# A two-layer hybrid kernel: decay factors, a zero state and token tiles in another order

## The chip, the cores and the metric

One core of a Trainium2 chip. The metric is the device time of one execution in microseconds, lower is better. Engines are called by name: TensorE (PE; PEld for its weight loads), VectorE (DVE), ScalarE (ACT), GpSimd (POOL), SyncE (SP), which only issues DMA here.

## What is computed

512 tokens of width 1024 pass two layers, all in float32. Each layer is a mixer (an even one with RWKV-7 and HGRN2, an odd one with the gated delta rule and mLSTM) and a mixture of 32 experts, two per token, with a norm before each. Cut to what the change touches:

```python
# gated delta rule, chunk by chunk, state s starts at zero
v_new = u_c - w_c @ s
o = qd @ s + a_c @ v_new
s = s * gl + kd.T @ v_new            # not needed after the last chunk

# mLSTM, weights of key s for query t (t >= s)
d_log = bc[t] - bc[s] + igc[s]
d_w = exp(d_log - m_t)               # the decay factors
sc = (q @ k.T) * d_w
h = (inter_w * (q @ c) + sc @ v) / max(abs(den), exp(-m_t))

# end of the expert stages and the final norm
x = x + gate1 * y1 + gate2 * y2      # the two experts of a token
out = x * rsqrt(mean(x * x) + eps) * g
```

## The kernel before

The tokens lie in four tiles of 128 (`NT` = 4), features in eight groups of 128 (`KD` = 8). The program is a sequence of blocks; in a block each engine has its own instruction list, engines order themselves by semaphores, and a block ends when all engines are through. Order of the blocks: even layer, `moe` 0, odd layer, `moe` 1. Each `moe` streams the weights of 32 experts (3 MB each) through a ring of five places and ends in an object of class `Onward`, which fetches each tile's two expert results by DMA (SyncE's and ScalarE's queues, one result each, `fetched` and `fetched_too`), adds them to `h` on VectorE (`add`, L2072), squares and roots on ScalarE (`root`, L2088), inverts on VectorE.

`ToOdd` (L2104) follows `moe` 0. ScalarE scales a tile (`scale`), TensorE turns it into PSUM by 8 transposes (`turn`, L2136), ScalarE takes the low half (`take_low`, L2161, 4 activations), VectorE the high half (L2178), and TensorE multiplies the tile with mLSTM's value weights (`values`, L2144, 16 instructions, two per product in float32). The list on TensorE is turn 0, values 0, turn 1, values 1 and so on, and values of a tile waits for both takes.

`odd_project` (L2301) makes all projections of the odd layer, decay sums and the triangular systems. `delta_chunks` (L2594) completes the inverse, turns values and keys, then runs four chunks of 128 tokens for four heads of 128. Per chunk TensorE makes `ks` (state times keys, L2671), the state's part of the output (L2677), `vn` (L2681), `ds` (the state update, L2686), and the rest of the output (L2690); VectorE makes the right-hand side (L2742) and the state (four operations, L2746); ScalarE copies `vn` and the output out of PSUM (helper at L2701). The state is set to zero at the start (L2724). GpSimd has no work in this block.

`mlstm` (L2750) then has no state: it forms all weights between 128-token tiles j <= i at once, 16 pairs of (head, j), each 128 keys by 512 - 128 j queries. Per pair: VectorE subtracts the key's sum from the row of queries (L2847) into one of four buffers, ScalarE takes the exponential (L2825), VectorE masks the first 128 columns (`causal`, L2872), TensorE makes the product of keys and queries into one of four banks (L2794), VectorE multiplies both and writes the weights (L2873). VectorE runs two pairs ahead with the subtraction (`lag`). When all 16 are written TensorE makes `NUM`, weights times values (L2805), ScalarE copies it (L2830), VectorE divides (L2880 to L2883) and normalises, TensorE begins the output projection (L1348) and a last block ends it; that block also issues the first expert loads of `moe` 1 (`first_experts`, L1504).

`ToEnd` (L2194) follows `moe` 1: after add, root and inverse of a tile, ScalarE scales the first three tiles (L2101), GpSimd multiplies them with the gain (L2217), VectorE does both for the last tile in one operation (L2240), behind a wait for GpSimd's three, and SyncE stores each tile (L2210).

## Time and profile before

| | us |
|---|---|
| median of 3 runs | 1438.99 |
| lowest, highest | 1438.01, 1447.69 |
| the profiled execution | 1439.11 |
| its span in the trace | 1437.3 |
| mean granted TensorE clock | 0.945 of full |
| busy over the span: TensorE | 1201.1 (84%) |
| VectorE, ScalarE, GpSimd | 520.5, 303.9, 149.4 |

Times in the trace count from the span's start. The profiled execution's own time is the span and 1.8 us around it. A row of the timeline gives start and length of a run of like instructions (`x8` is eight of them), and in brackets how long the engine sat idle before and what released it. Matmul instructions are pipelined, so a run's length includes the tail of its last one. The granted clock is a share of 2.4 GHz; 0.50 is 1.2 GHz.

### The profile page before, as it was taken

To read this page: it belongs to the slowest core of one execution; us is meant where nothing else is said; L and a number is where in the kernel's file an instruction comes from. 1 tells how busy PE (TensorE), PEld (TensorE's weight loads), DVE (VectorE), ACT (ScalarE), POOL (GpSimd) and SP (SyncE) were. 2 spreads that over 40 slices of the span, in tenths; PEclk is the share of its full clock that TensorE was granted. 3 is DMA by queue.
4 is the path that set the end of the run, shared out by engine and by line. 5 is a ranking of instruction groups with operands and counts; after the bars stand their busy time and mean duration, and the time that the engine had idled before them with its cause. 6 is when DMAs were issued, how large, how long until landed. Compare 5 with 4: busy or idle time off the path is not lost. (4 is left out here: it accounts for less than half of the span.)

```text
span 1437.3 us, 21695 instructions
## 1 busy us (share of the span) xinstructions
PE 1201.1 (84%) x9086; PEld 745.1 (52%) x9086; DVE 520.5 (36%) x1084; ACT 303.9 (21%) x567; POOL 149.4 (10%) x208
## 2 busy tenths in 40 slices
PE   5999999997994897777579999999789569877770
PEld 3445444897553775555334444546555357645450
DVE  2267731357416321111133341762551452111114
ACT  2252112315213200000033125311311230000002
POOL 0000000000003122121200000000000032211212
PEclk9999999997996999999989999999999779999995
DMA  4203230003265699999841131030308359999994
GB/s 163 100 19 118 82 107 15 2 2 119 69 287 203 237 416 414 416 416 416 335 138 58 59 117 59 6 88 10 118 0 343 123 196 405 415 415 416 415 388 183
DMA packets 98899, 283.44 MB, mean 197 GB/s; under 512 B 36249, under 2 KB 37392, under 8 KB 82418
## 3 DMA queue, kind: packets, MB, share of 16 engines
q1 hardware_dynamic: 89522, 261.05, 47.0%
q0 software_dynamic: 7552, 16.80, 3.2%
q10 hardware_dynamic: 1728, 4.21, 0.7%
q8 instruction: 72, 1.18, 0.3%
q14 instruction: 25, 0.20, 0.0%
HBM read 264.98 MB, written 25.43 MB: 202 GB/s over the span
## 5 line engine op out<-in xcount | busy, mean ns | idle before, releaser
L1936 PE MATMUL psum<-ring,work 128*64 128x128 f32 x3328 | 208.5, 280 | 69.8 <-issue 54.7
L1936 PEld LDWEIGHTS psum<-ring,work 128*64 128x64 f32 x3328 | 188.0, 140 | 113.8 <-issue 86.3
L2401 PE MATMUL psum<-ring,work 128*128 128x512 f32 x448 | 192.8, 592 | 0.0
L496 PE MATMUL psum<-ring,work 128*128 128x512 f32 x416 | 179.4, 593 | 1.6 <-PEq L257 1.0
L2401 PEld LDWEIGHTS psum<-ring,work 128*128 128x128 f32 x448 | 85.1, 190 | 106.6 <-issue 106.6
L496 PEld LDWEIGHTS psum<-ring,work 128*128 128x128 f32 x416 | 78.9, 190 | 100.5 <-issue 99.7
L2000 ACT ACTIVATE work<-psum 128x128 f32<-128x128 f32 x62 | 17.2, 277 | 415.1 <-PE psum L1936 415.1
L1946 PE MATMUL psum<-ring,work 128*64 128x512 f32 x416 | 98.3, 593 | 2.7 <-DVE work L2018 2.7
L1378 PE MATMUL psum<-work 128*128 128x512 f32 x192 | 85.2, 593 | 3.5 <-PEq L1093 1.8
L1894 POOL DMA_INDIRECT moe_y_rows<-work,moe_dest x62 | 61.0, 984 | 163.8 <-DVE work L2029 163.8
L2029 DVE COPY work<-psum 128x512 f32<-128x512 f32 x62 | 42.9, 691 | 90.5 <-PE psum L1946 90.5
L2018 DVE COPY work<-psum 128x128 f32<-128x128 f32 x64 | 18.6, 291 | 153.7 <-PE psum L1941 153.7
L2015 DVE TENSOR_TENSOR work<-work,psum 128x128 f32<-128x128 f32 x64 | 18.4, 287 | 136.0 <-PE psum L1936 136.0
L1936 PE MATMUL psum<-work 128*64 128x128 f32 x768 | 48.4, 280 | 14.8 <-issue 13.0
L1908 POOL COPY work<-work 128x512 f32 x62 | 37.8, 610 | 204.8 <-PE psum L1936 179.0
L1378 PEld LDWEIGHTS psum<-work 128*128 128x128 f32 x192 | 35.2, 190 | 42.2 <-issue 42.2
L1936 PEld LDWEIGHTS psum<-work 128*64 128x64 f32 x768 | 43.3, 140 | 25.9 <-issue 21.2
L1946 PEld LDWEIGHTS psum<-ring,work 128*64 128x64 f32 x416 | 28.2, 137 | 32.8 <-issue 32.8
L1616 POOL IOTA work<- 128x32 int32 x2 | 0.3, 154 | 385.0 <-POOLq L144 385.0
L1668 PE MATMUL psum<-ident,work 128*128 128x128 f32 x128 | 23.5, 358 | 17.9 <-DMA work<-moe_x_rows,moe_x_from 14.3
L1426 DVE TENSOR_TENSOR h<-h,psum 128x512 f32<-128x512 f32 x16 | 11.0, 688 | 72.0 <-PE psum L1378 71.8
L2144 PE MATMUL psum<-work,ring 128*128 128x512 f32 x64 | 31.4, 649 | 3.0 <-ACT ring L2161 3.0
(538 smaller groups left out, 1475.3 us busy)
## 6 DMA issues: line engine op xcount, KB each, us to landing
ring<-in_moe_w_gate SPq DMA_DIRECT2D x52, 1024.0 KB, 23.7
ring<-in_moe_w_up SPq DMA_DIRECT2D x52, 1024.0 KB, 23.2
ring<-in_moe_w_down SPq DMA_DIRECT2D x52, 1024.0 KB, 23.4
work<-in_od_w_in SPq DMA_DIRECT2D x8, 2048.0 KB, 7.9
work<-in_ev_w_in SPq DMA_DIRECT2D x7, 2048.0 KB, 8.1
work<-in_moe_w_gate SPq DMA_DIRECT2D x12, 1024.0 KB, 24.0
work<-in_moe_w_up SPq DMA_DIRECT2D x12, 1024.0 KB, 23.8
work<-in_moe_w_down SPq DMA_DIRECT2D x12, 1024.0 KB, 24.0
```

Source lines behind the costliest of these rows:

```text
L496: last = nc.tensor.matmul(bank, w[:, k, P * jj:P * jj + P], m.hT[:, k, :], start=(k == 0), stop=(k == KD - 1))
L1378: last = nc.tensor.matmul(b.bank[4 + i if n else i % 2][:, :], y(k)[:, P * i:P * i + P], w[:, n, k, :], start=(k == 0), stop=(k == KD - 1))
L1668: last = nc.tensor.transpose(b.bank[2 + (2 * n + half) % 6][:, P * q:P * q + P], staged[n].rearrange("p (q k) -> p k q", k=KD)[:, 4 * half ...
L1894: return nc.gpsimd.indirect_dma_start(rows, bass.IndirectOffsetOnAxis(to, 0), result, None, bounds_check=2 * Y_TOP - 1, oob_is_err=False)
L1908: nc.gpsimd.tensor_copy(xw[e % 2], xs[:, :, bass.ds(at, WIN)]).then_inc(xw_ready, 1)
L1936: last = nc.tensor.matmul(bank[WIN * f:WIN * f + WIN, 0:P], x[:, k, :], w[:, k, P * f:P * f + P], start=(k == 0), stop=(k == KD - 1))
L1946: made = nc.tensor.matmul(in_y[WIN * half:WIN * half + WIN, :], hid_T[:, f, :], w_down[s][:, f, 512 * half:512 * half + 512], start=(f == ...
L2015: nc.vector.tensor_tensor(hid[:, :], silu, in_up[:, 0:P], ALU.mult).then_inc(ready, 1)
L2018: nc.vector.tensor_copy(hid_T[:, :, :], in_turned[:, 0:P].rearrange("p (f s) -> p f s", f=2)).then_inc(ready, 1)
L2029: nc.vector.tensor_copy(y[e % Y_BUFS], in_y).then_inc(y_ready, 1)
L2144: last = nc.tensor.matmul(b.bank[4 + i], m.hT[:, k, P * i:P * i + P], m.w[:, 0, k, :], start=(k == 0), stop=(k == KD - 1))
L2401: last = nc.tensor.matmul(bank, w[:, k, P * j:P * j + P], m.hT[:, k, :], start=(k == 0), stop=(k == KD - 1))
```

## The change

In the hand-over the turn of the next tile stands between the two halves of a tile's values, and from the second tile on both results are waited for together, on one semaphore. In the tail GpSimd and ScalarE's scaling are gone; VectorE makes each tile's final product in one operation, in its list behind the adds of the next tile. In the delta rule, chunk 0 leaves out the products with the zero state and its right-hand side, its state is a plain copy, and the last chunk makes no state update. Between the chunks each of the four chunks now also makes the decay factors of one mLSTM head: subtraction on VectorE, exponential on ScalarE, mask on GpSimd, written where the weights will stand. In mLSTM only the final multiplication is left on VectorE, in place, behind a wait for GpSimd's mask (`d_masked`). The diff, cut to its core:

```diff
--- before.py
+++ after.py
@@ -2064,8 +2064,8 @@
         self.waste = b.ring[:, 20480:20480 + D]
-        self.fetched_too = [b.sem(f"{tag}_fetched_too{i}") for i in range(NT)]
         self.fetched = [b.sem(f"{tag}_fetched{i}") for i in range(NT)]
+        self.fetched_too = [b.sem(f"{tag}_fetched_too")] + self.fetched[1:]
         self.added, self.squared, self.rooted, self.known, self.scaled = (
@@ -2073,9 +2073,10 @@
         if which == 0:
-            dve.wait_ge(self.fetched[i], 16)
+            dve.wait_ge(self.fetched[i], 32 if i else 16)
         else:
-            dve.wait_ge(self.fetched_too[i], 16)
+            if i == 0:
+                dve.wait_ge(self.fetched_too[0], 16)
             dve.wait_ge(self.added, 2 * i + 1)
@@ -2137,20 +2138,21 @@
 
-        def values(i):
-            for k in range(KD):
-                if k % 4 == 0:
-                    pe.wait_ge(self.high_taken if k else self.low_taken, i + 1)
+        def values(i, first):
+            pe.wait_ge(self.high_taken if first else self.low_taken, i + 1)
+            for k in range(first, first + KD // 2):
                 last = nc.tensor.matmul(b.bank[4 + i], m.hT[:, k, P * i:P * i + P], m.w[:, 0, k, :],
                                         start=(k == 0), stop=(k == KD - 1))
-            last.then_inc(self.mv_made, 1)
+            if first:
+                last.then_inc(self.mv_made, 1)
 
         turn(0)
         pe.wait_ge(w_in, 16)
         for i in range(NT):
-            if i:
-                turn(i)
-            values(i)
+            values(i, 0)
+            if i < NT - 1:
+                turn(i + 1)
+            values(i, KD // 2)
 
@@ -2211,10 +2213,7 @@
     def pool(self, pool):
-        pool.wait_ge(self.gain_in, 16)
-        for i in range(NT - 1):
-            pool.wait_ge(self.scaled, i + 1)
-            self.b.nc.gpsimd.tensor_tensor(self.y[:, i, :], self.y[:, i, :], self.gain, ALU.mult).then_inc(self.ready, 1)
+        pass
 
@@ -2223,22 +2222,24 @@
             self.root(act, i)
-            if i < NT - 1:
-                self.scale(act, i, self.y[:, i, :])
 
     def vector(self, dve, gate1, gate2):
+
+        def normed(i):
+            dve.wait_ge(self.known, i + 1)
+            self.b.nc.vector.scalar_tensor_tensor(self.y[:, i, :], self.b.h[:, i, :], self.b.rstd[:, i:i + 1], self.gain,
+                                                  ALU.mult, ALU.mult).then_inc(self.ready, 1)
+
+        dve.wait_ge(self.gain_in, 16)
         for i in range(NT):
             self.add(dve, i, 0, gate1)
             if i:
                 self.invert(dve, i - 1)
             self.add(dve, i, 1, gate2)
+            if i:
+                normed(i - 1)
         self.invert(dve, NT - 1)
-        dve.wait_ge(self.known, NT)
-        dve.wait_ge(self.gain_in, 16)
-        i = NT - 1
-        dve.wait_ge(self.ready, NT - 1)
-        self.b.nc.vector.scalar_tensor_tensor(self.y[:, i, :], self.b.h[:, i, :], self.b.rstd[:, i:i + 1], self.gain,
-                                              ALU.mult, ALU.mult).then_inc(self.ready, 1)
+        normed(NT - 1)
 
@@ -2591,6 +2592,19 @@
 
+PAIRS = [(h, j) for h in range(NH) for j in range(NT)]
+PAIR_AT = {pair: sum(NT - j for _, j in PAIRS[:n]) for n, pair in enumerate(PAIRS)}
+
+
+def ml_weights(m, h, j, i, width=1):
+
+    first = P * (PAIR_AT[h, j] + i - j)
+    if h < 3:
+        return m.QKx[:, :, :].rearrange("p a t -> p (a t)")[:, first:first + P * width]
+    first -= P * PAIR_AT[3, 0]
+    return flat(m.KB)[:, first:first + P * width]
+
+
 def delta_chunks(b, m):
...
@@ -2666,30 +2681,41 @@
                 in_ks, in_vn, in_ds, in_o = b.bank[0], b.bank[2], b.bank[6], b.bank[4 + c % 2]
-                pe.wait_ge(state, c + 1)
+                if c == 0:
+                    pe.wait_ge(x128_out, 2)
+                else:
+                    pe.wait_ge(state, c)
+                    for h in range(NH):
+                        last = nc.tensor.matmul(in_ks[:, P * h:P * h + P], m.KW[:, h, tok], S[:, P * h:P * h + P],
+                                                start=True, stop=True)
+                    last.then_inc(ks_made, 1)
+                    if c >= 2:
+                        pe.wait_ge(o_taken, c - 1)
+                    for h in range(NH):
+                        nc.tensor.matmul(in_o[:, P * h:P * h + P], m.QG[:, h, tok], S[:, P * h:P * h + P], start=(h == 0),
+                                         stop=False, skip_group_check=True)
+                    pe.wait_ge(rhs_ready, c)
                 for h in range(NH):
-                    last = nc.tensor.matmul(in_ks[:, P * h:P * h + P], m.KW[:, h, tok], S[:, P * h:P * h + P], start=True, stop=True)
-                last.then_inc(ks_made, 1)
-                pe.wait_ge(x128_out, 2)
-                if c >= 2:
-                    pe.wait_ge(o_taken, c - 1)
-                for h in range(NH):
-                    nc.tensor.matmul(in_o[:, P * h:P * h + P], m.QG[:, h, tok], S[:, P * h:P * h + P], start=(h == 0), stop=False,
-                                     skip_group_check=True)
-                pe.wait_ge(rhs_ready, c + 1)
-                for h in range(NH):
-                    last = nc.tensor.matmul(in_vn[:, P * h:P * h + P], XT[:, NH * c + h, :], RHS[:, P * h:P * h + P],
-                                            start=True, stop=True)
+                    last = nc.tensor.matmul(in_vn[:, P * h:P * h + P], XT[:, NH * c + h, :],
+                                            RHS[:, P * h:P * h + P] if c else VBt[:, 0, P * h:P * h + P], start=True, stop=True)
                 last.then_inc(vn_made, 1)
                 pe.wait_ge(vn_ready, c + 1)
+                if c < NT - 1:
+                    for h in range(NH):
+                        last = nc.tensor.matmul(in_ds[:, P * h:P * h + P], KDt[:, c, P * h:P * h + P], VN[:, P * h:P * h + P],
+                                                start=True, stop=True)
+                    last.then_inc(ds_made, 1)
                 for h in range(NH):
-                    last = nc.tensor.matmul(in_ds[:, P * h:P * h + P], KDt[:, c, P * h:P * h + P], VN[:, P * h:P * h + P],
-                                            start=True, stop=True)
-                last.then_inc(ds_made, 1)
-                for h in range(NH):
-                    last = nc.tensor.matmul(in_o[:, P * h:P * h + P], AT[:, NH * c + h, :], VN[:, P * h:P * h + P], start=False, stop=True,
-                                            skip_group_check=True)
+                    last = nc.tensor.matmul(in_o[:, P * h:P * h + P], AT[:, NH * c + h, :], VN[:, P * h:P * h + P],
+                                            start=(c == 0 and h == 0), stop=True, skip_group_check=True)
                 last.then_inc(o_made, 1)
+
+        @block.gpsimd
+        def _(pool):
+            for n, (h, j) in enumerate(PAIRS):
+                pool.wait_ge(d_exp, n + 1)
+                t = ml_weights(m, h, j, j)
+                nc.gpsimd.tensor_tensor(t, t, b.causal[:, :], ALU.mult).then_inc(d_masked, 1)
 
@@ -2714,6 +2740,10 @@
                 copy(VN, b.bank[2]).then_inc(vn_ready, 1)
+                for j in range(NT):
+                    act.wait_ge(d_in, NT * c + j + 1)
+                    t = ml_weights(m, c, j, j, NT - j)
+                    nc.scalar.activation(t, t, ACT.Exp, scale=-1.0).then_inc(d_exp, 1)
                 act.wait_ge(o_made, c + 1)
@@ -2721,7 +2751,6 @@
             V = nc.vector
-            V.memset(S, 0.0).then_inc(state, 1)
             dve.wait_ge(p5_made, 1)
@@ -2738,13 +2767,22 @@
             for c in range(NT):
-                dve.wait_ge(ks_made, c + 1)
-                V.tensor_tensor(RHS, b.bank[0], VBt[:, c, :], ALU.add).then_inc(rhs_ready, 1)
-                dve.wait_ge(ds_made, c + 1)
-                for h in range(NH):
-                    s = S[:, P * h:P * h + P]
-                    last = V.scalar_tensor_tensor(s, s, m.gl[:, h, c:c + 1], b.bank[6][:, P * h:P * h + P], ALU.mult, ALU.add)
-                last.then_inc(state, 1)
+                if c:
+                    dve.wait_ge(ks_made, c)
+                    V.tensor_tensor(RHS, b.bank[0], VBt[:, c, :], ALU.add).then_inc(rhs_ready, 1)
+                for j in range(NT):
+                    V.tensor_scalar(ml_weights(m, c, j, j, NT - j), m.GB[:, c, P * j:T],
+                                    m.cols[:, j, FGATE + c:FGATE + c + 1], 0.0, ALU.subtract, ALU.max).then_inc(d_in, 1)
+                if c < NT - 1:
+                    dve.wait_ge(ds_made, c + 1)
+                    if c == 0:
+                        last = V.tensor_copy(S, b.bank[6])
+                    else:
+                        for h in range(NH):
+                            s = S[:, P * h:P * h + P]
+                            last = V.scalar_tensor_tensor(s, s, m.gl[:, h, c:c + 1], b.bank[6][:, P * h:P * h + P],
+                                                          ALU.mult, ALU.add)
+                    last.then_inc(state, 1)
 
@@ -2755,28 +2793,12 @@
     w_out = d["od_w_out"][0].rearrange("(k p) n -> p k n", p=P)
-    at, n = {}, 0
-    for h in range(NH):
-        for j in range(NT):
-            at[h, j] = n
-            n += NT - j
-    SC = m.QKx[:, :, :].rearrange("p a t -> p (a t)")
-    SC2 = flat(m.KB)
-
-    def weights(h, j, i, width=1):
-
-        if h < 3:
-            return SC[:, P * (at[h, j] + i - j):P * (at[h, j] + i - j + width)]
-        return SC2[:, P * (at[h, j] - 30 + i - j):P * (at[h, j] - 30 + i - j + width)]
-
-    D_ = flat(m.KW)
     NUM = m.hT[:, :, :].rearrange("p k t -> p (k t)")[:, 0:NT * NH * (HD + 1)].rearrange("p (c h v) -> p c h v", c=NT, h=NH)
     Ht = m.QG[:, :, :]
     den = m.stat[:, 0:16].rearrange("p (c h) -> p c h", c=NT)
     m.YC, m.YD = m.GM, m.V
-    pairs = [(h, j) for h in range(NH) for j in range(NT)]
     with nc.Block() as block:
-        s_made, s_taken, d_in, d_exp, n_made, n_taken = (b.sem(f"ml_{x}") for x in ("s", "s_taken", "d_in", "d_exp", "n", "n_taken"))
+        s_made, s_taken, d_masked, n_made, n_taken = (b.sem(f"ml_{x}") for x in ("s", "s_taken", "d_masked", "n", "n_taken"))
         squared, var_in, var_out, normed, turned, turned_taken, h_ready = (
...
@@ -2819,10 +2841,6 @@
                                  ACT.Square).then_inc(squared, 1)
-            for n, (h, j) in enumerate(pairs):
-                act.wait_ge(d_in, n + 1)
-                t = D_[:, 512 * (n % 4):512 * (n % 4) + T - P * j]
-                nc.scalar.activation(t, t, ACT.Exp, scale=-1.0).then_inc(d_exp, 1)
             act.wait_ge(var_in, 1)
@@ -2838,15 +2856,6 @@
             V = nc.vector
-            lag = 2
-
-            def exponent(n):
-                h, j = pairs[n]
-                if n >= 4:
-                    dve.wait_ge(s_taken, n - 3)
-                V.tensor_scalar(D_[:, 512 * (n % 4):512 * (n % 4) + T - P * j], m.GB[:, h, P * j:T],
-                                m.cols[:, j, FGATE + h:FGATE + h + 1], 0.0, ALU.subtract, ALU.max).then_inc(d_in, 1)
-
             def mean_square(i, squares):
@@ -2861,17 +2870,11 @@
 
-            for n in range(lag):
-                exponent(n)
-            for n, (h, j) in enumerate(pairs):
-                if n + lag < 16:
-                    exponent(n + lag)
-                dve.wait_ge(d_exp, n + 1)
+            for n, (h, j) in enumerate(PAIRS):
+                dve.wait_ge(d_masked, n + 1)
                 dve.wait_ge(s_made, n + 1)
-                t = D_[:, 512 * (n % 4):512 * (n % 4) + T - P * j]
-                link(V.tensor_tensor(t[:, 0:P], t[:, 0:P], b.causal[:, :], ALU.mult))
-                V.scalar_tensor_tensor(weights(h, j, j, NT - j), b.bank[n % 4][:, 0:T - P * j], HD ** -0.5, t,
-                                       ALU.mult, ALU.mult).then_inc(s_taken, 1)
+                t = ml_weights(m, h, j, j, NT - j)
+                V.scalar_tensor_tensor(t, b.bank[n % 4][:, 0:T - P * j], HD ** -0.5, t, ALU.mult, ALU.mult).then_inc(s_taken, 1)
             dve.wait_ge(squared, 1)
```

## Rows read from the trace of the kernel before

**Rows 1.** The page, 40 equal slices of the span: share of DMA time in tenths.
```profile
DMA  4203230003265699999841131030308359999994
```

**Rows 2.** The chain that ended last, in order of time: start, us, what.
```profile
1420.77 6.57 POOL ring L2217 x2
...
1432.23 1.29 DVE ring L2240
```

**Rows 3.** TensorE's timeline from 760: start, us, engine, line, operation.
```profile
770.29 110.03 PE L2401 MATMUL psum<-ring,work 128*128 128x512 f32 x256
```

**Rows 4.** The timeline of the hand-over, one tile.
```profile
738.28 7.13 PE L2144 MATMUL psum<-work,ring 128*128 128x512 f32 x16 [0.78 <-ACT ring L2161]
...
745.25 1.06 PE L2136 MATMUL psum<-ident,ring 128*128 128x128 f32 x8
...
745.89 1.14 ACT L2161 ACTIVATE ring<-psum,par 128x128 f32<-128x128 f32 x4 [4.96 <-PE psum L2136]
...
747.09 7.13 PE L2144 MATMUL psum<-work,ring 128*128 128x512 f32 x16 [0.78 <-ACT ring L2161]
```

**Rows 5.** The timeline of the tail, VectorE's adds.
```profile
1415.05 4.01 DVE L2080 SCALAR_TENSOR_TENSOR h<-ring,moe_gate,h 128x1024 f32<-128x1024 f32 x3 [8.31 <-DMA ring<-moe_y_rows]
...
1422.26 6.16 DVE L2080 SCALAR_TENSOR_TENSOR h<-ring,moe_gate,h 128x1024 f32<-128x1024 f32 x2
```

**Rows 6.** The timeline of the delta rule's chunks and the step into mLSTM.
```profile
1000.70 0.59 ACT L2701 ACTIVATE work<-psum 64x512 f32<-64x512 f32 x1 [0.34 <-PE psum L2662]
...
1002.53 1.16 PE L2681 MATMUL psum<-work 128*128 128x128 f32 x8
...
1004.38 1.16 PE L2686 MATMUL psum<-work,ring 128*128 128x128 f32 x8 [0.69 <-ACT work L2701]
...
1005.58 1.12 DVE L2746 SCALAR_TENSOR_TENSOR work<-work,psum 128x128 f32<-128x128 f32 x4 [3.10 <-PE psum L2686]
...
1006.75 1.16 PE L2671 MATMUL psum<-work,ring 128*128 128x128 f32 x8 [0.32 <-DVE work L2746]
...
1012.91 1.16 PE L2671 MATMUL psum<-work,ring 128*128 128x128 f32 x8 [0.32 <-DVE work L2746]
...
1024.94 0.60 ACT L2701 ACTIVATE ring<-psum 128x512 f32<-128x512 f32 x1 [2.14 <-PE psum L2690]
...
1025.85 2.40 PE L2794 MATMUL psum<-ring 128*128 128x512 f32 x8 [0.94 <-PEq L2609]
```

**Rows 7.** Groups by line and shape, 1025.7 to 1045.2: count, busy us, mean ns, idle before.
```profile
L2825 ACT ACTIVATE ring<-ring 128x512 f32<-128x512 f32 x4 | 2.5, 629 | 2.6 <-DVE ring L2847 2.6
...
L2873 DVE SCALAR_TENSOR_TENSOR ring<-psum,ring 128x512 f32<-128x512 f32 x3 | 2.1, 691 | 0.1
L2847 DVE TENSOR_SCALAR ring<-work 128x512 f32<-128x512 f32 x4 | 1.9, 478 | 0.7 <-PEq L2609 0.7
...
L2825 ACT ACT_TABLE_LOAD x1 | 1.3, 1283 | 0.0
```

**Rows 8.** Lines 2217 and 2080 alone: shortest, median, longest ns.
```profile
L2217 POOL TENSOR_TENSOR ring<-ring,work x3: 2349/3272/3322, 1420.8 to 1429.7; 128x1024 f32<-128x1024 f32 x3
...
L2080 DVE SCALAR_TENSOR_TENSOR h<-ring,moe_gate,h x8: 1278/1284/3368, 1415.1 to 1428.5; 128x1024 f32<-128x1024 f32 x8
```

**Rows 9.** The timeline, TensorE's first value products of mLSTM.
```profile
1045.18 0.94 PE L2805 MATMUL psum<-work,ring 128*128 128x129 f32 x6 [2.86 <-DVE work L2873]
...
1049.30 2.48 PE L2805 MATMUL psum<-work,ring 128*128 128x129 f32 x18
...
1055.86 1.91 PE L2812 MATMUL psum<-ident,ring 128*128 128x128 f32 x16
```

**Rows 10.** Stretches: us, busy (count) of PE, PEld, DVE, ACT, POOL, granted clock, DMA.
```profile
1025.80:1031.00 5.20, 2.61 (x9) 1.65 (x10) 2.33 (x7) 4.58 (x6) 0.00 (x0) 1.00 0.77 260
...
1038.00:1045.10 7.10, 3.33 (x10) 1.24 (x9) 6.82 (x22) 3.88 (x7) 0.00 (x0) 1.00 0.06 20
1045.10:1050.00 4.90, 4.82 (x28) 4.82 (x29) 4.55 (x5) 1.43 (x5) 0.00 (x0) 0.65 0.00 0
```

## What I predict, and how it is worked out

> **What bounds the kernel now.** I read the page first: its slices show long stretches in which the DMA engines are full (both expert stages), and between them a stretch with few transfers, the odd layer [rows 1]. Every edit lies outside the expert stages: in the hand-over from the first expert stage to the odd layer, in the odd layer's delta-rule and mLSTM blocks, and in the tail behind the last expert stage. So three questions decide: what ends last in each of these places, does a time saved there travel to the end, and is anything in the way. The chain that ended last shows the tail: at the end it runs through two GpSimd multiplications and one last VectorE operation, no TensorE [rows 2]. For the other places I read the timelines, since their chain isn't in the page's one.
>
> Does it travel? Behind the hand-over, TensorE runs the projections of the odd layer with no gap, 110 us in one piece [rows 3], up to the block of the delta rule; a hand-over that ends earlier starts this piece earlier. Its loads never made TensorE wait, and all but the first two are released by TensorE's own progress, so they move with it. Behind the odd layer the first expert loads of the next stage are issued by a block that starts when the odd layer ends, so the full-DMA stretch moves with it. I take all savings as passed on in full.
>
> **Part 1, the hand-over to the odd layer (L2124 to L2157).** Before: turn a tile (8 instructions), wait until ScalarE has taken it, then 16 matmul instructions of values. The values of one tile begin at 738.28, the next turn at 745.25, ScalarE's copy of it at 745.89 for 1.14 us, the next values at 747.09: a period of 8.81 us [rows 4], and the one after is alike. So 16 wide instructions take 745.25 - 738.28 = 6.97, or 0.43 us each; the turn itself issues in about 0.90 (1.06 less the tail of its last). 8.81 - 6.97 - 0.90 = 0.94 us per tile is waiting for ScalarE. With the next tile turned between the two halves of the values ahead, the copy lies under the second half, 8 x 0.43 = 3.5 us against 1.14 us. Three tiles are so treated: 3 x 0.94 = 2.8 us. Is the next tile scaled by then? ScalarE is idle for long before each copy, and its order (root, take, scale) only needs a turn that now comes earlier, so yes. VectorE's adds from the second tile on wait for both results at once; the adds waited for a transfer only once, before the first [rows 5] (the tail shows the same code), so that costs nothing, at most the 0.3 us by which an add could have started early. Bounds of the part: 2.3 (0.78 idle shown three times) to 2.9.
>
> **Part 2, the delta rule (L2665 to L2747).** Chunk 0 in before: products with a zero state start the chunk; the `vn` product starts at 1002.53, the update product, behind ScalarE's copy, 1.85 us later at 1004.38, the next chunk's first product at 1006.75 [rows 6]. Now `vn` waits only for ScalarE's copy, the one that starts at 1000.70 and takes 0.59: it starts at 1001.34, 1.19 us earlier. The update product follows at 1001.34 + 1.85 = 1003.19, and TensorE goes on to the output product. The first state is one copy of 128x512 (0.69 us, as L2873 at that width [rows 7]) in place of four updates that end 1.12 us after their start; it ends near 1005.1, and the next chunk begins when TensorE is free, 1003.19 + 1.94 = 1005.13 against 1006.75: 1.62 us saved. Chunks 1 and 2 keep their period, 6.16 us (1006.75 to 1012.91 [rows 6] and on, three alike). Chunk 3 has no update product, so its output product starts 0.99 earlier.
>
> Added to the chunks: 4 subtractions on VectorE, 4 exponentials on ScalarE, 4 masks on GpSimd. VectorE: 0.48 + 0.41 + 0.34 + 0.28 = 1.5 us per chunk (the widest in [rows 7]), placed behind the right-hand side, where it idles 3.1 us before each update [rows 6]: hidden; those of chunk 0 run before the chunk starts. Without that cover they would cost 1.5 us a chunk. ScalarE: 0.63 + 0.52 + 0.41 + 0.31, less overlap, 1.7 us, and a table load of 1.28 in chunk 0 alone [rows 7]. What queues behind them is the copy of the output, and behind that the `vn` copy of the next chunk. In chunk 0 the exponentials end near 1006.1, the output copy near 1006.7, the next `vn` copy is due at 1008.3 (0.65 before the update product at 1004.38 + 6.16 - 1.62); hidden. In chunk 3 nothing follows: the `vn` copy ends at 1021.2 (1004.38 + 3 x 6.16 - 1.62), exponentials near 1022.9, output copy at 1023.5, against 1025.54 (1024.94 + 0.60). So the block ends 2.0 to 2.1 us earlier; I take 2.1. The last mask ends near 1023.2.
>
> GpSimd's mask of 128x128 has no row. The nearest is its 1024-wide multiplication, 2.35 to 3.32 us [rows 8]; an eighth of it is 0.29 us, the whole 3.3 us is the far bound. Four masks come per 6.16 us, so up to 1.5 us each stays hidden. I take 0.3 to 0.4, near the eighth, since the other engines' rows fall nearly with width. The Trainium skill ("GPSIMD Engine Reference", Engine selection) says that GpSimd is about 2x slower than VectorE on elementwise work with two inputs and should not get it; L2217's 2.35 us against VectorE's 1.29 us at the same width agrees, and it would change the sum only if masks were on the path.
>
> Can a mask slow VectorE? In the tail two adds took 6.16 us together while GpSimd multiplied, against 1.28 each otherwise [rows 5, 8]: 3.6 us were lost over two multiplications, mostly theirs. An eighth of the worst, (3.37 - 1.28)/8 = 0.26 us per mask met, times 12 masks in three chunks with an update, is 3.1 us at most; 0 is the other bound. I take 0: the slowed adds read two arrays of SBUF, while the state update and the right-hand side read PSUM for one of theirs. The Trainium skill ("SBUF — State Buffer", Who interferes with whom) says that VectorE contends with GpSimd when it has two SBUF inputs or uses its two-port mode, and not otherwise; the slowed adds agree. By it the sum stays as it is, and by the pessimistic row it would be 3.1 us less.
>
> **Part 3, mLSTM's weights (L2812 to L2874).** Before: from the first product at 1025.85 to the first `NUM` product at 1045.18, 19.33 us [rows 6, 9]. VectorE carries it: subtraction, mask, product for each of 16 pairs, all in one queue with ScalarE's round trip, and the first waits for the table. Now only the final product is left on VectorE, widths 0.69 + 0.56 + 0.42 + 0.29 = 1.96 us per head at most (the widest in [rows 7]). TensorE's four pairs of a head are the `x8` of 2.40 us, 2.2 without its tail [rows 6]. With four banks the two overlap, TensorE is the longer: 4 x 2.2 + 0.2 (tail) + 0.3 (last product) = 9.1 to 9.2. Saved: 19.33 - 9.15 = 10.2 us (bounds 9.5 and 10.4).
>
> Then the clock. At 1045.1 to 1050 the granted clock was 0.65 (part of it at the lower level, 1.2 GHz), and 1.00 before; TensorE had been busy 3.33 of the 7.1 us before [rows 10]. The first 24 `NUM` instructions took 4.12 us (1045.18 to 1049.30 [rows 9]), the other 56 took 6.56 (to 1055.86), or 0.117 each; 24 at that pace are 2.8. With a dense product stage ahead (about 8.8 of 9.2 us busy) I expect no fall: 1.3 us saved. Bounds 0 and 1.3. The later steps (output gate, output projection) keep their lengths.
>
> **Part 4, the tail (L2213 to L2241).** Before: adds from 1415.05, the last operation 1432.23 to 1433.52, queued behind GpSimd's third multiplication [rows 2, 5]. Now VectorE does 8 adds and 4 final operations, 12 x 1.29 = 15.5, with four inversions and short semaphore gaps about 16.4 us: it ends at 1431.5. ScalarE's square and root of the last tile (1.55 us) lie under the third final operation, all but 0.4 of it, which is counted. 2.0 us saved; the store behind it is alone, where two ran together at the end in before, worth a few tenths I don't count. Bounds 1.3 and 2.3.
>
> **Sum.** 2.8 + 2.1 + 10.2 + 1.3 + 2.0 = 18.4 us. The profiled execution took 1439.1 us (span 1437.3, and 1.8 around it), the median of the runs is 1439.0, so one base serves both: 1439.1 - 18.4 = 1420.7 us.
>
> **Rivals.** (a) The clock falls all the same at the `NUM` products: 1.3 less, 1422.0. For it: there is still a small gap there; against: TensorE is dense ahead. 0.13. (b) Masks block the state updates: 3.1 less, 1423.8; 0.09. (c) The clock falls in the wait between the two blocks (1.4 us idle now, 0.94 before) and the product stage runs at the low level, 8.8 us longer, clock gain gone: 1430.8. Against: with 2.61 us busy of 5.2, the stretch from 1025.8 to 1031 still had 1.00 [rows 10]. 0.06. (d) Products and TensorE go in lockstep: 4 x (2.2 + 1.96) = 16.6 us, gain 2.7 in place of 10.2: 1428.2. Against: four banks. 0.04. (e) Turning amid the values gains nothing, because the scaled tile is late: 1423.5. 0.04. (f) Slower than before: GpSimd's masks form a chain of 16 that ends the block. It starts near 1005; it decides above (1023.2 - 1005)/16 = 1.1 us each, and eats the whole gain at (18.2 + 18.4)/16 = 2.3 us each. At 3.3 us each it ends at 1058: 1455. Only if a 128-wide mask costs as much as a 1024-wide one: 0.02. The forecast has 0.62.
>
> **How the numbers follow.** About 1% (14.4 us, below 1424.7) is what a measurement of this kernel can tell from no change. Forecast, (a), (b) and (e) lie below it, together 0.88; their errors and a median of few runs may push some over, so 0.83 faster. (c), (d) and that spill: 0.14 within 1%. (f) and the unforeseen: 0.03 slower. Range: low end, all upper bounds with the store's tenths and one or two us of run spread, 1416.5; high end, past (b) with lower bounds of the rest, 1426; it leaves out (c), (d), (f).
>
> **What would show it.** Part 1: TensorE's period per tile 7.9 us and no idle before L2144's second halves. Part 2: `vn` of chunk 0 straight behind the last 64-row copy; chunk period still 6.16 (longer means (b) or ScalarE late); masks near 0.3 us. Part 3: the product stage 9.2 us long, VectorE waiting for TensorE, granted clock 1.00 at the first `NUM` products. Part 4: adds of 1.29 us all along, last operation 2 us earlier. It is wrong if the expert stage takes up what is saved before it, if masks exceed 1.1 us, or if the clock falls inside the product stage.

## The result, and the profile after

The changed kernel's median is 1422.74 us (4 runs, 1421.45 to 1427.69), the kernel before took 1443.22 us in the runs beside it (4 runs, 1438.01 to 1447.69). The ratio is 0.9886 [0.985, 0.9922]: 1.1% faster, between 0.8% and 1.5%. It is not the quotient of these two medians, which is 0.9858 and lies in the same interval. The forecast was 1420.7 from 1439.1, 1.28% less, which lies in it too. The prediction gave 0.83 to a gain of more than about 1%; that line also lies inside the interval, so it isn't settled whether the gain passes it. The two profiled executions are 1439.11 and 1421.66 us (spans 1437.3 and 1420.0), so the profile has 17.3 us to account for, against 18.4 forecast.

The page of the changed kernel, the slices in tenths (compare [rows 1] for DMA):
```profile
PE   5999999997894898677769999999889479877771
PEclk9999999998996999999979999999999769999996
DMA  4203241003184699999951122021119359999994
```
To the width of a slice (36 us) the full-DMA stretches of the expert stages are as long as before; they start earlier. Where the 17.3 us came from, stage by stage, both kernels' profiled executions:

| stage | before | after | saved | forecast |
|---|---|---|---|---|
| up to the first values product (unchanged code) | | | 1.1 | 0 |
| first values product to the next block | 36.79 | 33.51 | 3.3 | 2.8 |
| delta rule (with 0.22 gained just ahead of it) | 25.15 | 25.90 | -0.5 | 2.1 |
| mLSTM's products, to the first `NUM` | 19.33 | 9.84 | 9.5 | 10.2 |
| `NUM` | 10.68 | 9.28 | 1.4 | 1.3 |
| output projection | 19.10 | 18.95 | 0.15 | 0 |
| tail, first add to last operation | 18.47 | 16.04 | 2.4 | 2.0 |

The delta rule is counted from ScalarE's last 64-row copy to mLSTM's first product. Hand-over, TensorE's timeline after (answers to [rows 3, 4]):
```profile
725.45 6.47 PE L2144 MATMUL psum<-work,ring 128*128 128x512 f32 x8 [0.66 <-ACT ring L2163]
731.76 1.06 PE L2137 MATMUL psum<-ident,ring 128*128 128x128 f32 x8
732.65 7.03 PE L2144 MATMUL psum<-work,ring 128*128 128x512 f32 x16
739.52 1.05 PE L2137 MATMUL psum<-ident,ring 128*128 128x128 f32 x8
740.41 7.03 PE L2144 MATMUL psum<-work,ring 128*128 128x512 f32 x16
747.28 1.06 PE L2137 MATMUL psum<-ident,ring 128*128 128x128 f32 x8
748.17 10.46 PE L2144 MATMUL psum<-work,ring 128*128 128x512 f32 x24
...
765.90 110.03 PE L2402 MATMUL psum<-ring,work 128*128 128x512 f32 x256
```
No bracket stands behind any later row: the copies lie under the second halves. The period is 739.52 - 731.76 = 7.76 us where it was 8.81, so 1.05 us less for each of three tiles. The first half takes 6.47 us for 8 instructions, 0.81 each where later ones take 0.43: the granted clock was 0.55 from 725.45 to 731.76, and 0.50 over the first values of before (726.56 to 732.00). The piece of 110.03 us has its old length and starts 4.39 us earlier.

The delta rule's first chunk, timeline after, TensorE, ScalarE and GpSimd (answers to [rows 6]):
```profile
996.09 0.59 ACT L2727 ACTIVATE work<-psum 64x512 f32<-64x512 f32 x1 [0.34 <-PE psum L2677]
996.83 1.59 PE L2699 MATMUL psum<-ring,work 128*128 128x128 f32 x8 [0.77 <-ACT work L2727]
998.46 0.60 ACT L2727 ACTIVATE work<-psum 128x512 f32<-128x512 f32 x1 [1.77 <-PE psum L2699]
999.07 1.28 ACT L2746 ACT_TABLE_LOAD   x1
999.11 2.07 PE L2705 MATMUL psum<-work,ring 128*128 128x128 f32 x8 [0.69 <-ACT work L2727]
1000.37 1.55 ACT L2746 ACTIVATE ring<-ring 128x512 f32<-128x512 f32 x4
1000.97 1.91 PE L2709 MATMUL psum<-work,ring 128*128 128x128 f32 x8
1001.08 1.69 POOL L2718 TENSOR_TENSOR ring<-ring,causal 128x128 f32<-128x128 f32 x4 [42.95 <-ACT ring L2746]
1002.68 1.76 PE L2689 MATMUL psum<-work,ring 128*128 128x128 f32 x8
...
1009.44 1.16 PE L2689 MATMUL psum<-work,ring 128*128 128x128 f32 x8 [0.32 <-DVE work L2783]
...
1015.60 1.16 PE L2689 MATMUL psum<-work,ring 128*128 128x128 f32 x8 [0.32 <-DVE work L2783]
```
`vn` does start straight behind the last 64-row copy, as forecast. But the same eight instructions that take 1.16 us at 1009.44 take 1.59, 2.07, 1.91 and 1.76 us in chunk 0. The stretches of it, columns as in [rows 10], show what slowed them:
```profile
995.00:997.00 2.00, 1.23 (x20) 1.12 (x18) 0.32 (x2) 1.18 (x2) 0.00 (x0) 1.00 0.00 0
997.00:999.00 2.00, 1.42 (x8) 1.12 (x7) 0.00 (x0) 0.54 (x1) 0.00 (x0) 0.58 0.00 0
999.00:1001.00 2.00, 1.89 (x9) 1.90 (x10) 0.00 (x0) 1.97 (x4) 0.00 (x0) 0.50 0.03 8
1001.00:1003.00 2.00, 2.00 (x11) 2.00 (x11) 0.69 (x1) 0.99 (x4) 1.69 (x4) 0.50 0.00 0
```
The granted clock fell to its lower level (0.50, 1.2 GHz) and stayed there until about 1004. The fall came within `vn` (1.59 us long, not 1.13), so behind the wait of 0.77 us ahead of it and before the one of 0.69. TensorE was busy for 1.23 of the 2.00 us up to 997: the waits for ScalarE's copies stand open now. In the kernel before, which gets there 4.61 us later, the products with the zero state began at 1000.59, straight behind those that ScalarE's copies wait for, and the clock was 1.00. Its stretch over them:
```profile
1001.00:1003.00 2.00, 2.00 (x19) 1.92 (x18) 0.69 (x1) 0.29 (x1) 0.00 (x0) 1.00 0.03 8
```

mLSTM's products, timeline after:
```profile
1021.99 8.87 PE L2816 MATMUL psum<-ring 128*128 128x512 f32 x32 [1.44 <-PEq L2623]
...
1029.67 0.69 DVE L2877 SCALAR_TENSOR_TENSOR work<-psum,work 128x512 f32<-128x512 f32 x1 [0.42 <-PE psum L2816]
1030.68 1.08 DVE L2877 SCALAR_TENSOR_TENSOR work<-psum,work 128x384 f32<-128x384 f32 x3 [0.32 <-PE psum L2816]
1031.83 0.94 PE L2827 MATMUL psum<-work,ring 128*128 128x129 f32 x6 [0.96 <-DVE work L2877]
```
TensorE is the longer, as forecast, and VectorE waits for it. Behind TensorE's last product, however, three of VectorE's products are still to do (1.08 us), not one. The clock was 1.00 over the `NUM` products that follow. The tail, VectorE alone, and its two groups (answers to [rows 2, 5, 8]):
```profile
1400.18 2.67 DVE L2081 SCALAR_TENSOR_TENSOR h<-ring,moe_gate,h 128x1024 f32<-128x1024 f32 x2 [8.45 <-DMA ring<-moe_y_rows]
1403.16 1.29 DVE L2081 SCALAR_TENSOR_TENSOR h<-ring,moe_gate,h 128x1024 f32<-128x1024 f32 x1 [0.31 <-DMA ring<-moe_y_rows]
...
1414.94 1.28 DVE L2230 SCALAR_TENSOR_TENSOR ring<-h,rstd,work 128x1024 f32<-128x1024 f32 x1
```
```profile
L2081 DVE SCALAR_TENSOR_TENSOR h<-ring,moe_gate,h 128x1024 f32<-128x1024 f32 x8 | 10.3, 1284 | 8.9 <-DMA ring<-moe_y_rows 8.8
L2230 DVE SCALAR_TENSOR_TENSOR ring<-h,rstd,work 128x1024 f32<-128x1024 f32 x4 | 5.1, 1280 | 0.0
```
All twelve take 1.28 us. The wait for both results of a tile cost 0.31 us once, the bound given for it.

### The profile page after: what moved, and what is told of

Its sections match the earlier page's. It is cut to its first block and busy times, and to the rows that moved or that the text cites. A ratio compares the mean times of both kernels' runs of the same rounds, so it can differ in the third digit from the quotient of the medians.

```text
span 1420.0 us, 21626 instructions
## 1 busy us (share of the span) xinstructions
PE 1190.9 (84%) x9062; PEld 738.9 (52%) x9062; DVE 513.4 (36%) x1062; ACT 298.4 (21%) x564; POOL 147.5 (10%) x221
## 3 DMA queue, kind: packets, MB, share of 16 engines
HBM read 264.98 MB, written 25.43 MB: 205 GB/s over the span
## 5 line engine op out<-in xcount | busy, mean ns | idle before, releaser
L1378 PE MATMUL psum<-work 128*128 128x512 f32 x192 | 85.2, 593 | 3.5 <-PEq L2800 1.8
L2015 DVE TENSOR_TENSOR work<-work,psum 128x128 f32<-128x128 f32 x64 | 18.4, 288 | 135.7 <-PE psum L1936 135.7
L1378 PEld LDWEIGHTS psum<-work 128*128 128x128 f32 x192 | 35.2, 190 | 42.2 <-issue 42.2
L1348 PE MATMUL psum<-work 128*128 128x512 f32 x64 | 29.4, 620 | 3.0 <-DVE work L2891 2.5
```

The source lines that it names most:

```text
L1348: b.nc.tensor.matmul(b.bank[4 + i][:, :], y(k)[:, P * i:P * i + P], w[:, 1, k, :], start=(k == 0), stop=False)
L1378: last = nc.tensor.matmul(b.bank[4 + i if n else i % 2][:, :], y(k)[:, P * i:P * i + P], w[:, n, k, :], start=(k == 0), stop=(k == KD - 1))
L2015: nc.vector.tensor_tensor(hid[:, :], silu, in_up[:, 0:P], ALU.mult).then_inc(ready, 1)
```

## The experiments

All later runs were on one chip. The gaps between versions of the changed kernel are small beside the spread of one kernel's executions (before: 1432.23 to 1448.44 over the 25 beside a1 to a4), so the stages of the profiled executions carry most of the reading. In the table lengths are in us; "chunk 0" says whether the clock fell there.

| run | the time, us (runs) | hand-over | delta rule | chunk 0 | products | `NUM` |
|---|---|---|---|---|---|---|
| before | 1439.11 (profiled) | 36.79 | 25.15 | no | 19.33 | 10.68 |
| after | 1421.66 (profiled) | 33.51 | 25.90 | fell | 9.84 | 9.28 |
| a1 | 1426.5 (10) | 33.41 | 24.76 | no | 11.16 | 9.28 |
| a2 | 1425.87 (4) | 33.51 | 23.14 | no | 9.83 | 9.28 |
| a3 | 1439.19 (10) | 36.90 | 22.70 | no | 19.30 | 10.67 |
| a4 | 1434.43 (10) | 36.52 | 25.15 | no | 9.46 | 9.28 |
| b1 | 1425.91 (1) | 33.61 | 25.90 | fell | 9.83 | 9.28 |
| b2 | 1426.37 (1) | 33.34 | 25.89 | fell | 9.84 | 9.28 |
| b3 | 1422.21 (1) | 33.36 | 25.89 | fell | 9.84 | 9.28 |
| b4 | 1425.61 (4) | 30.72 | 23.13 | no | 9.83 | 9.28 |
| c1 | 1419.14 (1) | 36.83 | 23.19 | no | 9.84 | 9.28 |
| c2 | 1418.7 (6) | 30.72 | 23.14 | no | 9.83 | 9.28 |
| c3 | 1424.74 (6) | 33.40 | 23.19 | no | 9.84 | 9.28 |
| c4 | 1440.3 (1) | 32.29 | 22.70 | no | 19.36 | 11.79 |
| d1 | 1420.38 (1) | 33.56 | 26.55 | fell | 9.83 | 9.28 |
| d2 | 1428.57 (1) | 35.28 | 25.73 | fell | 9.84 | 9.28 |
| d3 | 1435.97 (1) | 33.68 | 25.43 | fell | 19.31 | 10.68 |
| d4 | 1430.98 (1) | 32.30 | 23.12 | no | 9.84 | 9.28 |

### One part at a time

**a1**: the changed kernel with chunk 0's old work back (products with the zero state, its right-hand side, the state's four operations); only the last update stays out.
```diff
-                if c == 0:
-                    pe.wait_ge(x128_out, 2)
-                else:
-                    pe.wait_ge(state, c)
+                pe.wait_ge(state, c + 1)
...
+                pe.wait_ge(x128_out, 2)
...
+            V.memset(S, 0.0).then_inc(state, 1)
```


> The changed kernel with chunk 0 of the delta rule undone: the products with the zero state, the right-hand side and the four state operations are back; the last update stays left out. Measure: from the start of ScalarE's last 64-row copy to mLSTM's first product (25.15 us before, 25.90 changed). Theory (quiet TensorE lowers the clock): these products kept TensorE busy, the granted clock stays 1.00 from 997 to 1004 where the changed kernel had 0.50, and the stretch takes 24.6 to 24.8, 1.2 us less than changed. Rival (the new work of the other engines, or the earlier start, lowers it): the clock falls to 0.50 all the same and the stretch takes 26.5 or more.

Ratio 0.992 [0.9889, 0.9951]. The clock stayed at 1.00 in chunk 0, and the block took 24.76 us, 1.1 less than the changed kernel's 25.90 though it does more work. But the fall came one stage later, over mLSTM's products, which took 11.16 in place of 9.84; the stretch, columns as before:
```profile
1025.00:1030.00 5.00, 4.83 (x11) 2.68 (x12) 1.86 (x4) 3.19 (x2) 0.00 (x0) 0.66 0.77 245
```
So in this execution the fall was put off, not avoided: 24.76 + 11.16 is 35.92, against 25.90 + 9.84 = 35.74.

**a2**: the changed kernel with spare 128x128 products, three ahead of `vn` and three behind it, into a bank that chunk 0 doesn't use. They only fill TensorE's two waits.
```diff
+def fill(b, bank, count):
+    for _ in range(count):
+        b.nc.tensor.matmul(bank[:, 0:P], b.ident[:, :], b.ones[:, :], start=True, stop=True)
...
                 if c == 0:
+                    fill(b, b.bank[0], 3)
                     pe.wait_ge(x128_out, 2)
...
                 last.then_inc(vn_made, 1)
+                if c == 0:
+                    fill(b, b.bank[0], 3)
```


> The changed kernel with 3 spare products of 128x128 into an unused bank before chunk 0's vn product and 3 behind it, in the two waits. Theory (quiet TensorE): clock 1.00 throughout, and the gain that was predicted appears: the stretch takes 23.0 to 23.3 us, 2.7 less than changed, 1420 us in all or a little less. Rival (other engines or the start): clock 0.50 again, stretch 25.9 or more. Second rival (the fall is chance, in some executions only): the executions of this and of the changed kernel differ by as much among themselves.

TensorE's timeline in a2:
```profile
1005.24 0.94 PE L2611 MATMUL psum<-ones,ident 128*128 128x128 f32 x6
1006.01 1.14 PE L2706 MATMUL psum<-ring,work 128*128 128x128 f32 x8
1006.99 0.83 PE L2611 MATMUL psum<-ones,ident 128*128 128x128 f32 x6
1007.84 1.16 PE L2714 MATMUL psum<-work,ring 128*128 128x128 f32 x8
```
The spare products end before the real ones could begin, every length is the full-clock one, and the block takes 23.14 us: 2.76 less than in the changed kernel and 2.01 less than before, the 2.1 forecast. The whole kernel's median was 1425.87 (ratio 0.9879 [0.9816, 0.9943]): 1420 or less was expected, and 2.8 us is not to be seen in four runs.

**a3**: the kernel before, with only the zero products and the last update left out.

> The kernel before with the zero state's products and the last update left out and nothing else changed. Theory (quiet TensorE): the clock falls to 0.50 in chunk 0 also without decay factors and with the old hand-over; the stretch takes about 25.3 us against 25.15 before, so no gain in all (within 1 us). Rival (new work of ScalarE, VectorE and GpSimd lowers it or delays it): clock 1.00 and 22.4 to 22.6 us, 2.6 us gained.

Ratio 0.9984 [0.9955, 1.0012], no difference to be measured. My expectation of a fall was refuted: the clock was 1.00 and the block took 22.70. The stage became 2.45 us shorter, and `NUM` kept its old fall (10.67).

**a4**: the kernel before, with only the decay factors moved into the chunks (and the shared semaphore of the two fetches).

> The kernel before with the decay factors made in the delta rule's chunks and nothing else (but for the shared semaphore of the fetches). Chunks keep 6.16 us and the stretch its 25.15 (hidden work) with the clock at 1.00; from mLSTM's first product to the first NUM product 9.8 us in place of 19.33, the 80 NUM instructions 9.3 in place of 10.7 with clock 1.00: 10.9 us gained in all, 1428 on a run whose before is 1439. A rival by which masks or exponentials cost time in the chunks would show a period above 6.16.

Ratio 0.9943 [0.9909, 0.9977]. The delta rule keeps 25.15: the added work is hidden, in full. The products took 9.46 (9.8 expected) and `NUM` 9.28. So 9.87 + 1.40 = 11.3 us of the gain in stages are this part's; the ratio shows 0.57%, 8 us, and its interval ends at 0.91%, 13 us. The median, 1434.43 us, is above the 1428 expected.

### The tail, and what GpSimd does to VectorE there

**b1** puts three multiplications of 128x1024 that nobody needs on GpSimd into the changed tail, **b2** three memsets of the same size.
```diff
     def pool(self, pool):
-        pass
+        for i in range(NT - 1):
+            pool.wait_ge(self.known, i + 1)
+            self.b.nc.gpsimd.tensor_tensor(self.b.work[:, 8192 + D * i:8192 + D * i + D], self.b.work[:, 4096:4096 + D], self.gain, ALU.mult)
```
and in b2 the last line is
```diff
+            self.b.nc.gpsimd.memset(self.b.work[:, 8192 + D * i:8192 + D * i + D], 0.0)
```


> The changed kernel with three multiplications of 128x1024 on GpSimd back in the tail, each started by a tile's inversion as before, but into unused places that nobody waits for: their work without their order. Theory (GpSimd's reads block VectorE's operations with two SBUF inputs): one of VectorE's adds or final operations per multiplication takes 2.5 to 3.4 us in place of 1.28, and the last of them ends 4 to 6 us later than in the changed kernel (16.0 us after the first add). Rival (the adds before were slowed by stores or by the order of waits): all stay at 1.28 and the tail at 16.0. Its delta rule is that of the changed kernel: by the theory that quiet TensorE lowers the clock, chunk 0 has 0.50 again and 25.9 us; if it is chance, 23.2.

> As the run before, with three memsets of 128x1024 on GpSimd in place of the multiplications: GpSimd writes and reads nothing. Theory (only GpSimd's reads block): VectorE's operations stay at 1.28 us and the tail at 16.0. Rival (any GpSimd work blocks): 2.2 us for those that meet one (1.28 + 0.95). The delta rule as in the changed kernel, again 25.9 or 23.2 us.

One tile of b1 in the timeline, VectorE and GpSimd, and then one of b2:
```profile
1408.67 1.29 DVE L2081 SCALAR_TENSOR_TENSOR h<-ring,moe_gate,h 128x1024 f32<-128x1024 f32 x1
1408.78 3.38 POOL L2218 TENSOR_TENSOR work<-work 128x1024 f32<-128x1024 f32 x1 [2.43 <-DVE rstd L2087]
...
1409.87 3.38 DVE L2232 SCALAR_TENSOR_TENSOR ring<-h,rstd,work 128x1024 f32<-128x1024 f32 x1
```
```profile
1409.09 1.28 DVE L2081 SCALAR_TENSOR_TENSOR h<-ring,moe_gate,h 128x1024 f32<-128x1024 f32 x1
1409.19 0.95 POOL L2218 MEMSET work<- 128x1024 f32 x1 [10.43 <-DVE rstd L2087]
1410.30 1.28 DVE L2232 SCALAR_TENSOR_TENSOR ring<-h,rstd,work 128x1024 f32<-128x1024 f32 x1
```
In b1 the add, which began first, keeps its 1.29 us and the multiplication stretches to 3.38 (2.35 at its shortest in [rows 8]); the final operation behind it stretches too and ends 1.09 us after the multiplication does (1412.16 and 1413.25). The two take turns. Three final operations met one: 3 x 2.1 = 6.3 us, and from the first add to the last operation b1 took 21.87 us, 5.8 more than the changed kernel. In b2 each memset lies beside an add, neither is slowed, and the tail took 16.17. In the kernel before it was adds that met the multiplications [rows 5, 8]; they too read two arrays of SBUF, so I take the same for what had slowed them. What b1 and b2 show agrees with the Trainium skill ("SBUF — State Buffer", Who interferes with whom), by which VectorE with two SBUF inputs contends with a GpSimd operation that reads, and not with one that only writes.

**b3** is the changed kernel once more.

> The changed kernel once more, for the place where the clock falls. If removing the zero products does it: chunk 0 at 0.50, 25.9 us from the last 64-row copy to mLSTM's first product. If it is chance where the fall lands: 23.2 us there in this or in the two runs beside it, and a fall at another quiet place (mLSTM's first products, the output projection).

Its clock fell in chunk 0 again (25.89).

### Filling more waits, and what makes the clock fall

**b4** is a2 with spare products at two more places: 14 behind the first fetch, ahead of the hand-over's first turn, and 9 ahead of the output projection.
```diff
+        pe.wait_ge(self.fetched[0], 16)
+        fill(b, b.bank[7], 14)
         turn(0)
...
                     pe.wait_ge(n_taken, 8)
+                    fill(b, b.bank[7], 9)
```


> The changed kernel with spare products of 128x128 in four waits of TensorE: 14 before the hand-over's first turn (from the arrival of the first result), 3 and 3 in chunk 0, 9 before the output projection. If quiet stretches lower the clock and spare work holds it: the hand-over's first values run at 0.43 us per instruction in place of 0.85 (3 us gained), the output projection takes 17.5 in place of 18.95, the delta rule 23.1: together 5 to 7 us less than the changed kernel, 1416 to 1417. Rival (the clock doesn't follow such short work): hand-over 33.5 as before, output projection 17.5 or 19 by chance.

The hand-over fell to 30.72, since its first half now ran at the full clock (3.67 us for the 6.47 above, granted clock 1.00):
```profile
736.63 3.67 PE L2144 MATMUL psum<-work,ring 128*128 128x512 f32 x8 [1.53 <-ACT ring L2165]
```
The other kernels with the new hand-over, whose wait is open, took 32.29 to 33.68. The output projection took 17.47 for 18.95, but nothing shows that the spare products did that: without any there, the changed kernel took 17.48 in b3 and in c3 as well. The median of b4 was 1425.61 us, where 1416 to 1417 had been expected. **c2** is this kernel again beside **c3**, the changed kernel, with more runs of each.

> The version with spare products in four waits once more, on one chip with the changed kernel. Stage by stage it was 2.8 (hand-over), 2.8 (delta rule) and 0 to 1.5 (output projection) us shorter than the changed kernel. If that reaches the end: 5.5 to 7 us below the changed kernel in the medians. If the expert stages or a fall of the clock elsewhere take it back: no difference beyond the spread of some 4 us.

> The changed kernel, timed beside the version with spare products: 17 us below the kernel before by the stages, about 1423 on a chip whose before is 1440; delta rule 25.9 us again if the place of the fall is fixed by the program.

c2: 1418.7 us, ratio 0.9846 [0.9813, 0.9878]. c3: 1424.74 us, ratio 0.9881 [0.9849, 0.9914]. The medians lie 6.0 us apart, as expected, while b4 had not shown it. The version with spare products is likely the fastest; the intervals still overlap, so I don't call it shown. In the profiled execution of c3, chunk 0 kept the full clock:
```profile
1007.52 1.13 PE L2699 MATMUL psum<-ring,work 128*128 128x128 f32 x8 [0.77 <-ACT work L2727]
1009.34 1.16 PE L2705 MATMUL psum<-work,ring 128*128 128x128 f32 x8 [0.69 <-ACT work L2727]
```
and over `vn` and the wait behind it the stretch is
```profile
1007.30:1009.30 2.00, 1.13 (x8) 0.97 (x8) 0.00 (x0) 0.68 (x2) 0.00 (x0) 1.00 0.00 0
```
Same program, same waits of 0.77 and 0.69 us, no fall, and the block took 23.19 us: the open waits make a fall possible, not certain.

**c1** is the changed kernel with the old hand-over, **c4** the kernel before with the new hand-over and without the zero products. They were to tell whether the decay factors (fall in c1, not in c4) or the hand-over (the other way round) bring the fall.

> The changed kernel with the old hand-over (turn, then all 16 value instructions). The delta rule of the changed kernel took 25.9 us in four executions with the clock at 0.50 in chunk 0, that of the kernel before with only the zero products left out took 22.7 with the clock at 1.00. Theory A (the earlier start: where the quiet stretch lies in time since the hand-over decides): clock 1.00 and 23.2 us here. Theory B (the decay factors' work on the other engines brings it down): 0.50 and 25.9 us here too.

> The counterpart: the kernel before with the zero products left out and the new hand-over, decay factors still made in the mLSTM block. Theory A (where the quiet stretch lies): clock 0.50 in chunk 0 and about 25.3 us. Theory B (the decay factors): clock 1.00 and 22.7 us.

Neither fell (23.19, 22.70). As rules without exception both theories are refuted. As tendencies they are not, by one execution each: c3 did not fall either, a program that had fallen twice (after, b3).

**d1, d2, d3** then lengthen the suspected cause: on the changed kernel, on c1 and on c4, ScalarE copies `vn` of chunk 0 three times in a row, so that TensorE waits 1.95 us there and not 0.69. **d4** is a2 once more.
```diff
                 act.wait_ge(vn_made, c + 1)
+                if c == 0:
+                    for n in range(2):
+                        copy(VN, b.bank[2]).then_inc(b.sem("gd_twice"), 1)
+                        act.wait_ge(b.sem("gd_twice"), n + 1)
                 copy(VN, b.bank[2]).then_inc(vn_ready, 1)
```


> The changed kernel with ScalarE's copy behind chunk 0's vn product made three times (the same copy, each behind the one before): TensorE waits 1.3 us longer there. Theory (the length of the quiet stretch decides how often the clock falls): 0.50 in chunk 0 or right behind it, and the delta rule takes 27 us or more (24.5 by the longer wait alone, 2.7 by the fall). Rival (the fall is independent of what TensorE does there): 24.5 us, or a fall as often as in the changed kernel (four executions of five).

> The same doubled wait in the changed kernel with the old hand-over, where the clock had stayed at 1.00 and the delta rule took 23.19 us. Theory: it falls now, 27 us. Rival: 24.5 us, clock 1.00.

> The same doubled wait in the kernel before with the zero products left out and the new hand-over, where the clock had stayed at 1.00 and the delta rule took 22.70 us. Theory: it falls now, 26.5 us. Rival: 24.0 us, clock 1.00.

> The changed kernel with 3 and 3 spare products in chunk 0 once more. Three executions with them had no fall in chunk 0, four of eight of the kernels without them and without the zero products had one. Theory: 23.1 us and clock 1.00 again; one fall here would refute that the spare products hold the clock.

The block took 26.55, 25.73 and 25.43 us: the longer wait itself and a fall on top, in all three. In d1, though, the fall came within `vn`, which took 1.54 us, ahead of the lengthened wait, as in the changed kernel itself: its number fits what was expected, but its fall says nothing of the lengthening. In d2 and d3 `vn` ran at the full clock and the fall came at the end of the lengthened wait (d2) or just behind it (d3), in the two programs that had not fallen with the short one. In d3, which has neither the decay factors nor work on GpSimd there, TensorE's timeline is
```profile
1001.30 1.13 PE L2686 MATMUL psum<-ring,work 128*128 128x128 f32 x8 [0.77 <-ACT work L2707]
1004.38 1.17 PE L2692 MATMUL psum<-work,ring 128*128 128x128 f32 x8 [1.95 <-ACT work L2707]
1005.37 1.89 PE L2696 MATMUL psum<-work,ring 128*128 128x128 f32 x8
```
and its stretches are
```profile
1002.57:1004.57 2.00, 0.19 (x1) 0.19 (x2) 0.00 (x0) 1.69 (x3) 0.00 (x0) 1.00 0.00 0
1004.57:1006.57 2.00, 2.00 (x14) 2.00 (x14) 0.69 (x1) 0.00 (x0) 0.00 (x0) 0.71 0.03 8
1006.57:1008.57 2.00, 2.00 (x12) 2.00 (x11) 0.00 (x0) 0.60 (x1) 0.00 (x0) 0.50 0.00 0
```
In d3 the clock was 1.00 through the wait and fell when TensorE was busy again, so the stretch that is slow need not be the one that was quiet. Without a fall the blocks would be 24.5, 24.5 and 24.0. d2 and d3 lost less than the 27 and 26.5 expected because the fall came later.

Counted over all profiled executions: the first wait open, 5 falls within `vn` in 11 (after, b1, b2, b3, d1 against a3, c1, c3, c4, d2, d3); of the six that did not fall there, the two with the second wait lengthened fell behind it, the four with 0.69 us did not; first wait filled with zero or spare products, none in 7 (before, a1, a4, a2, b4, c2, d4). Like against like, with both the moved factors and the new hand-over in the program: 5 of 6 with the wait open (after, b1, b2, b3, d1 against c3), none of 5 with it filled (a1, a2, b4, c2, d4). One rival no run holds fixed, the moment at which TensorE comes there. The five that fell reached the last 64-row copy between 996.1 and 1001.0 us, the six open ones that did not between 1000.5 and 1007.4; of the filled ones c2 (998.2) and a1 (1000.4) came as early and did not fall there.

## Why the prediction was right or wrong

**Direction and total.** The kernel became faster, and the hand-over, the products, `NUM` and the tail became shorter by the mechanisms told; the delta rule did not. What was saved ahead of the last expert stage travelled through it (the first fetch of its results moved from 1410.56 to 1395.57 us). That it did so to 0.03 us is in part luck: from the last block of the odd layer (L1378) to the first add it took 335.66 us before and 335.69 after, and 332.3 to 338.6 in the other profiled executions. The size was 17.3 us in the profiled pair and 1.1% by the ratio, short of the 18.4 forecast. Of the 17.3, 1.1 came from code that the change doesn't touch and 0.15 from the output projection; the forecast stages gave 16.1. So the total is near because a miss of 2.6 us in Part 2 and one of 0.7 in the products met gains that nobody had forecast, and terms that came out a little above their bounds.

**Part 1** (2.8, measured 3.3): the step held, though its size lies above its bound of 2.9. Each tile gave 1.05 us, not 0.94: beside the wait, the turn and the values now follow one another with less between them (16 values in 6.87 us for 6.97). Rival (e) is out.

**Part 2** (2.1, measured -0.5) is the step that failed, at "it starts at 1001.34, 1.19 us earlier ... 1.62 us saved". The starts came as told, but I priced every length in chunk 0 at the 1.16 us of before, and asked of the clock only at `NUM` and between the blocks (rival c), not where the change itself opens TensorE's waits. Where the clock didn't fall the step holds: c3's 23.19 against 25.15 is 1.96 saved, and against a1's 24.76 the zero products are worth 1.57, forecast 1.62. With a fall 2.7 us go back. Part 2 put the clock in chunk 0 at nothing, and the runs showed the fall in its place. Why the clock falls within `vn` in some executions I leave open: of those with the first wait open, 5 of 6 fell there with both the moved factors and the new hand-over in the program, and none of 5 with one of them or neither. The two together may matter, or the moment, or it is chance; c1 and c4 were not repeated.

**Masks** (0.3 to 0.4 us each, took 0 for blocking). They took 0.45:
```profile
L2718 POOL TENSOR_TENSOR ring<-ring,causal x12: 445/454/463, 1001.1 to 1015.0; 128x128 f32<-128x128 f32 x12
```
More than my eighth, and hidden all the same. Rival (b) is out: a row of masks ran from 1007.61 for 1.69 us, and the state's four operations beside it, from 1008.26, took 1.12 us in all as in before. Chunk periods stayed 6.16 us. Rival (f) is out with it.

**Part 3, products** (10.2, measured 9.5): right mechanism, one term mis-sized. From TensorE's last product to the first `NUM` I allowed 0.3 us, one product of VectorE; three were outstanding, 1.08 us, and the first `NUM` began 0.97 us behind the end of TensorE's last. The sum was also added up wrongly: 8.8 + 0.2 + 0.3 is 9.3, not 9.1 to 9.2. Rival (d) is out. Rival (c), a fall of the clock over this stage, did not come in the changed kernel (9.84 in after, b3 and c3), but it did in a1, at 1.3 us and not the 8.8 it was priced at. In a4 the same stage took 9.46, with VectorE's last four back to back; why VectorE waits 0.32 us more in the changed kernel I did not find.

**Part 3, clock at `NUM`** (1.3, measured 1.4): right (the granted clock was 1.00 from 1031.83 to 1036.80), in every kernel with the moved factors, and in none without (a3 10.67, c4 11.79, d3 10.68). Rival (a) is out.

**Part 4** (2.0, measured 2.4, just above its bound of 2.3): the mechanism held. A GpSimd multiplication slows a VectorE operation with two SBUF inputs, as b1 shows, and with them gone all twelve operations take 1.28 us.

**The spread.** I allowed one or two us for it. One program's executions differ by 10 (c3: 1417.64 to 1427.67 over 6) to 16 us (before: 1432.23 to 1448.44 over 25). Part of it is the clock in code that the change leaves alone. One unchanged stretch, before and then after:
```profile
330.00:400.00 70.00, 60.54 (x738) 42.16 (x739) 42.38 (x72) 28.59 (x55) 0.00 (x0) 0.85 0.36 126
```
```profile
330.00:400.00 70.00, 57.87 (x736) 39.19 (x736) 42.39 (x72) 28.36 (x55) 0.00 (x0) 0.90 0.37 128
```
Over the other kernels' profiled executions it was between 0.73 and 0.90, also between two of one program.

## What to carry to other kernels

Before leaving out work that costs nothing to compute, look at what it covered: here the zero products took 1.6 us, and where the clock fell once they were gone, that cost 2.7. When such work goes, price what stands behind the open wait at both clock levels. A few spare products in such a wait cost nothing here, as they ended before the awaited copy (block 23.14 us in a2, 23.19 in c3, where the clock had not fallen either). In a stage where one engine's stream ends last, count all that another engine still has queued behind its last product, not one operation; and test a gain of 2 us by the stage in the profile, since medians of a few runs can't see it.

## What the runs showed of the hardware that I had not expected

- The same program fell to the low clock in chunk 0 in one execution and not in another (b3 25.89, c3 23.19 us), and where it doesn't fall in one place it may in the next (a1's products, 11.16 us against 9.84).
- TensorE's clock was still 1.00 through a wait of 1.95 us and fell once the work was dense again (d3); in d1 and in the changed kernel it had fallen within `vn`, behind a wait of 0.77 us.
- A GpSimd multiplication and a VectorE operation with two SBUF inputs take turns, 1.28 us becoming 3.38 on VectorE and 2.35 becoming 3.38 on GpSimd; a memset of the same size costs nothing (b1, b2).
- A 128x128 multiplication on GpSimd takes 0.45 us, where an eighth of the unhindered 1024-wide one is 0.29.
